# The value projection of groups 1 to 7 as seven block products

**Trace summary.** How to read it: one execution, slowest core, us unless ns; L and a number is a source line. 1 busy time by engine, 2 the same in 40 slices (tenths; PEclk the granted TensorE clock), 3 DMA queues, 4 the chain that set the end, 5 groups by cost and what they waited for, 6 DMA issues and landing times.

```text
span 1645.4 us, 27135 instructions
## 1 busy us (share of the span) xinstructions
PE 1615.8 (98%) x9276; PEld 1223.5 (74%) x9276; DVE 748.0 (45%) x1962; ACT 459.7 (28%) x957; POOL 610.3 (37%) x1003
## 2 busy tenths in 40 slices
PE   9999999999999999999989999999999999999996
PEld 6767676767767676766677878787877878888885
DVE  4457575666657575766412232323323333323323
ACT  2515151513325151514111222222212222222222
POOL 1101111111102011011243464646566576677766
PEclk9999999999999999999989999999999999999998
DMA  9631706143341507064588688888797888889981
GB/s 277 214 140 66 255 0 206 49 138 117 101 154 54 201 3 239 1 208 147 210 308 282 258 297 303 298 297 300 287 344 293 325 318 308 334 314 343 342 310 58
DMA packets 165527, 357.84 MB, mean 217 GB/s; under 512 B 37574, under 2 KB 40551, under 8 KB 162536
## 3 DMA queue, kind: packets, MB, share of 16 engines
q1 hardware_dynamic: 131528, 303.11, 52.1%
q0 software_dynamic: 33952, 54.10, 9.2%
HBM read 329.43 MB, written 68.89 MB: 242 GB/s over the span
## 4 chain that ended last, share of the span: by engine, by line
PE 92%; SPq 2%; DMA 2%; DVE 1%; issue 1%; ACT 0%; POOL 0%; POOLq 0%; DVEq 0%; ACTq 0%
PE ps L1130 31%; PE ps L896 19%; PE ps L1208 13%; PE ps L990 10%; PE ps L924 6%; PE ps L1142 3%; PE ps L1111 3%; PE ps L977 3%; PE ps L1026 1%; PE ps L1035 1%; PE ps L954 1%; PE ps L937 1%; PE ps L881 1%; DMA acc_rows<-gate_sb 1%; SPq L445 1%
## 5 line engine op out<-in xcount | busy, mean ns | idle before, releaser
L386 POOL TENSOR_TENSOR pad<-mhalf 128x1 f32<-128x1 f32 x292 | 108.9, 373 | 881.5 <-DVE vmv L1521 252.2
L1130 PE MATMUL ps<-w_out_sb,w_in_sb 128*128 128x128 f32 (+4 forms) x3072 | 394.1, 288 | 4.1 <-issue 4.1
L1130 PEld LDWEIGHTS ps<-w_out_sb,w_in_sb 128*128 128x128 f32 x3072 | 383.8, 192 | 15.4 <-issue 15.1
L896 PE MATMUL ps<-cols_sb,w_in_sb 128*128 128x256 f32 (+1 forms) x1728 | 359.6, 368 | 0.0
L896 PEld LDWEIGHTS ps<-cols_sb,w_in_sb 128*128 128x128 f32 x1728 | 311.8, 190 | 44.7 <-issue 6.5
L1771 DVE TENSOR_TENSOR w_out_sb<-ps,w_out_sb 128x128 f32<-128x128 f32 (+4 forms) x128 | 39.2, 307 | 356.8 <-ACT w_out_sb L1384 356.7
L1384 ACT ACTIVATE w_out_sb<-ps 128x156 f32<-128x156 f32 (+4 forms) x124 | 36.1, 291 | 443.8 <-PE ps L1130 443.8
L1130 PE MATMUL ps<-w_out_sb,rows_sb 128*128 128x156 f32 (+4 forms) x1024 | 137.3, 287 | 0.0
L1130 PEld LDWEIGHTS ps<-w_out_sb,rows_sb 128*128 128x128 f32 x1024 | 131.3, 191 | 0.0
L990 PE MATMUL ps<-w_out_sb,cols_sb 128*128 128x512 f32 x280 | 122.5, 592 | 0.0
L924 PE MATMUL ps<-w_in_sb,cols_sb 128*128 128x512 f32 x272 | 122.3, 599 | 0.0
(11 more groups left out here) (283 smaller groups left out, 1970.8 us busy)
## 6 DMA issues: line engine op xcount, KB each, us to landing
w_in_sb<-in_w_gate SPq DMA_DIRECT2D x32, 2048.0 KB, 8.7
w_in_sb<-in_w_up SPq DMA_DIRECT2D x16, 2048.0 KB, 17.1
w_in_sb<-in_w_down SPq DMA_DIRECT2D x16, 2048.0 KB
rows_sb<-in_w_up SPq DMA_DIRECT2D x16, 2048.0 KB, 17.0
cols_sb<-in_w_down SPq DMA_DIRECT2D x16, 2048.0 KB, 13.1
w_out_sb<-in_w_out SPq DMA_DIRECT2D x28, 1024.0 KB, 6.5
w_out_sb<-w_mixed SPq DMA_DIRECT2D x20, 1024.0 KB, 5.9
rows_sb<-in_x SPq DMA_DIRECT2D x34, 512.0 KB, 4.3
```

Source lines behind the costliest of these rows:

```text
L386: return eng.tensor_tensor(pad[:, n:n + 1], mhalf[:, 0:1], mhalf[:, 0:1], ALU.mult)
L896: mm = pe.matmul(bank[:, cc * n:(cc + 1) * n], w_in_v[:, k, col:col + P], hT[:, k, 0:n], start=(k == 0), stop=(k == KD - 1))
L1130: mm = pe.matmul(bank[:, m * CH:m * CH + size], w[:, k, f * P:(f + 1) * P], xTm[:, k, 0:size], start=(k == 0), stop=(k == KD - 1))
```

**Old kernel.**

| what | value |
|---|---|
| median of 3 runs | 1646.01 us (1645.38 to 1646.88) |
| the profiled execution's own time | 1646.96 us |
| its span in the trace | 1645.4 us |
| granted TensorE clock, mean | 0.989 |
| TensorE matmul busy | 1615.8 us, 98% |
| TensorE weight load busy | 1223.5 us, 74% |
| VectorE busy | 748.0 us, 45% |
| ScalarE busy | 459.7 us, 28% |
| GpSimd busy | 610.3 us, 37% |
| chain that ended last | 92% TensorE matmuls |
| lines 896 / 924 in that chain | 19% / 6% of the span |

**Task.**

```python
h = rms_norm(x, lp['norm1_g'])            # x is N x 1024
z = h @ lp['w_in']                        # w_in is 1024 x 2048
u_a = z[..., :D_A]                        # D_A = 512
v_a = z[..., D_A:2 * D_A]
x_b = z[..., 2 * D_A:2 * D_A + D_B]
g_b = z[..., 2 * D_A + D_B:]
vn = group_layer_norm(v_a, ...)           # four groups of 128 columns
out_a = u_a * (w_s @ vn + b)              # per 128-frame chunk and column group
...                                       # out_b: causal conv, RG-LRU, gelu(g_b)
x = x + concat(out_a, out_b) @ lp['w_out']
x = x + hier_moe(rms_norm(x, lp['norm2_g']))
```

**Modification.** In groups 1 to 7 the value product (256 rows of `hT`, 1024 deep, 512 columns of weights) is cut in two by depth and in two by columns or rows, and computed as seven products of 128 rows, depth 512 and 256 columns in place of eight. `value_weights` forms three sums of weight blocks in group 0 and overwrites one block of `w_in` in place (it is loaded again before the group `last`); the three sums are stored in DRAM and loaded into `gate_sb` at the end of each group of the loop. `input_sums` forms four sums of input blocks on VectorE between the second and the third channel block of the convolution. `values` is the new TensorE part, and `value_sums` combines the seven results on VectorE into `vn`, after which the statistics read `vn` in SBUF, not the PSUM bank. ScalarE copies the first product out of PSUM. Two more bank uses, `v2` and `v3`, enter the rotation of PSUM banks. The declarations of the new semaphores and of the DRAM array `v_weight_sums` are left out here.

```diff
@@ -86,6 +86,7 @@
         jobs += [f"h2T{t}a", f"h2T{t}b"] if t < prev else []
     jobs += (["lg0"] if prev else []) + ["v0"] + (["lp1"] if prev > 1 else [])
     jobs += [f"v{t}" for t in range(1, tiles)] + (["lg1"] if prev > 1 else [])
+    jobs += [] if plain else ["v2", "v3"]
     jobs += [f"ga{c}" for c in range(NC)] + ["gg0", "gg1"] + (["pf"] if prev else [])
     jobs += [f"s{t}" for t in range(tiles)] + ["u0", "u1"]
     jobs += [f"xT{j}" for j in range(4)] if ahead else []
@@ -156,8 +158,11 @@
         gate_m = sb("gate_sb", [P, 4, NC, G])
         aT, qT, gt = (gate_m[:, i] for i in range(3))
         sS = xcT
+        v_w = [w_in_v[:, 4 * i:4 * i + 4, DA + G * j:DA + G * j + G] for j in range(2) for i in range(2)]
+        h_k = [hT[:, 4 * i:4 * i + 4, P * j:P * j + P] for i in range(2) for j in range(2)]
         sums = gate_m[:, 3].rearrange("p a b -> p (a b)").rearrange("p (s k n) -> p s k n", s=2, k=4)
         gS = sb("gS", [P, NC, G])
+        h_sum = ri[:].rearrange("p a b c -> p (a b c)").rearrange("p (s k n) -> p s k n", s=4, k=4)
         vn = sb("vn", [P, GT, DA])
         g1b = sb("g1b", [P, D])
         g2b = sb("g2b", [P, D])
...
@@ -500,6 +513,14 @@
                     if t == 0:
                         wait_full(sp, seg, it, "xT3")
                     load_x(g + 2, t, xa, xa_loaded)
+                if seg == "first":
+                    for i, n in enumerate((1, 2, 4)):
+                        sp.wait_ge(vw_ready, n)
+                        sp.dma_start(v_sums[i], gate_f[:, 4 * G * i:4 * G * i + 4 * G]).then_inc(vw_loaded, 16)
+                if seg == "final":
+                    wait_full(sp, seg, it, "v3")
+                    sp.dma_start(v_w[2], win[:, 0:4, DA + G:2 * DA]).then_inc(v_back, 16)
+
                 def store_x1(t, job):
                     wait_out(sp, seg, it, job)
                     sp.dma_start(rows(acc, g, t)[:, 0:D], xr[:, t]).then_inc(acc_stored[t], 16)
@@ -523,6 +544,9 @@
                     wait_full(sp, seg, it, "p7")
                     load_q(2, quarter(0, 0))
                     store_x1(1, "p7")
+                    if seg == "loop":
+                        for i in range(3):
+                            sp.dma_start(gate_f[:, 4 * G * i:4 * G * i + 4 * G], v_sums[i]).then_inc(vw_loaded, 16)
                 else:
                     for t in range(tiles):
                         store_x1(t, f"o{t}1")
@@ -914,7 +938,11 @@
                 if prev > 0:
                     fold_halves(seg, it, 0)
                 first_use(w1_loaded[1], 16)
-                for t in range(tiles):
+                if seg == "last":
+                    pe.wait_ge(v_back, 16)
+                if seg in ("loop", "final"):
+                    values(seg, it, g)
+                for t in range(0 if seg in ("loop", "final") else tiles):
                     bank = wait_free(pe, seg, it, f"v{t}")
                     for k in range(KD):
                         if t == 1 and prev > 1 and k == 0:
@@ -982,6 +1010,27 @@
                 if ahead:
                     wait_out(pe, seg, it, "xT3")
 
+            def values(seg, it, g):
+
+                def product(bank, lo, lhs, w):
+                    for k in range(4):
+                        mm = pe.matmul(bank[:, lo:lo + G], lhs[:, k, :], w[:, k, :], start=(k == 0), stop=(k == 3))
+                    return mm
+
+                bank = [wait_free(pe, seg, it, f"v{i}") for i in range(2)]
+                product(bank[0], 0, h_k[0], v_w[0]).then_inc(v_one, 1)
+                halves(seg, it, 1)
+                product(bank[1], 0, h_k[2], v_w[1])
+                pe.wait_ge(h_sum_ready, 4 * g)
+                pe.wait_ge(vw_loaded, 48 * g)
+                product(bank[1], G, h_sum[:, 1], qT).then_inc(full(seg, "v1"), 1)
+                fold_halves(seg, it, 1)
+                product(bank[0], G, h_sum[:, 2], v_w[2]).then_inc(full(seg, "v0"), 1)
+                bank = [wait_free(pe, seg, it, f"v{i}") for i in (2, 3)]
+                product(bank[0], 0, h_sum[:, 0], aT).then_inc(full(seg, "v2"), 1)
+                product(bank[1], 0, h_sum[:, 3], v_w[3])
+                product(bank[1], G, h_k[3], gt).then_inc(full(seg, "v3"), 1)
+
             def products(seg, it, g):
 
                 def product(job, lhs, s):
@@ -1275,8 +1324,16 @@
                     ins.then_inc(read(seg, f"xb{p}"), 1)
                 if prev > 0:
                     halves(seg, it, 0)
+                def keep():
+
+                    act.wait_ge(v_one, g)
+                    nc.scalar.copy(gS[:, 0], ps[JOBS.bank(seg, "v0")][:, 0:G]).then_inc(v_kept, 1)
+
+                strassen = seg in ("loop", "final")
                 if prev > 1:
                     h2_columns(seg, it, 1, g - 1, squares(g - 1, "x1", prev - 1) + 1)
+                    if strassen:
+                        keep()
                     halves(seg, it, 1)
 
                 def next_squares():
@@ -1313,6 +1370,8 @@
                     if p:
                         act.wait_ge(q_ready, g + 1)
                         nc.scalar.activation(qT[:, :, 0:n], qT[:, :, 0:n], ACT.Sqrt, scale=-1.0).then_inc(gain_ready, 1)
+                    if strassen and p == 0:
+                        wait_out(act, seg, it, "v3")
                     bank = wait_full(act, seg, it, f"gg{p}")
                     v = bank[:, 0:2 * n].rearrange("p (c n) -> p c n", c=2)
                     nc.scalar.copy(gS[:, 2 * p:2 * p + 2, 0:n], v)
@@ -1489,6 +1548,8 @@
                 start_m(g * MAIN)
 
                 for c in range(NC):
+                    if c == 2 and seg in ("loop", "final"):
+                        input_sums(g)
                     if c % 2 == 0:
                         wait_out(dve, seg, it, f"xb{c // 2}")
                     if seg == "last":
@@ -1511,10 +1572,17 @@
                 if seg == "first":
                     dve.wait_ge(const_dma, 16 * N_CONST)
 
+                strassen = seg in ("loop", "final")
+                if strassen:
+                    value_sums(seg, it, g)
                 for t in range(tiles):
-                    bank = wait_full(dve, seg, it, f"v{t}")
+                    if strassen:
+                        cols = [vn[:, t, c * P:(c + 1) * P] for c in range(NC)]
+                    else:
+                        bank = wait_full(dve, seg, it, f"v{t}")
+                        cols = [bank[:, c * P:(c + 1) * P] for c in range(NC)]
                     for c in range(NC):
-                        ins = V.bn_stats(vst[:, t, c, :], bank[:, c * P:(c + 1) * P])
+                        ins = V.bn_stats(vst[:, t, c, :], cols[c])
                     link(ins)
                     carry(dve)
                     for c in range(NC):
@@ -1522,12 +1590,15 @@
                     ins.then_inc(var_ready, 1)
                     dve.wait_ge(vrs_ready, g * GT + t + 1)
                     for c in range(NC):
-                        ins = V.tensor_scalar(vn[:, t, c * P:(c + 1) * P], bank[:, c * P:(c + 1) * P],
+                        ins = V.tensor_scalar(vn[:, t, c * P:(c + 1) * P], cols[c],
                                               vmv[:, t, c, 0:1], vrs[:, t, c:c + 1], ALU.subtract, ALU.mult)
-                    ins.then_inc(read(seg, f"v{t}"), 1)
+                    ins.then_inc(v_even if strassen else read(seg, f"v{t}"), 1)
                     if t == 0 and prev > 1:
                         choose(seg, it, 1, g - 1)
-                    wait_out(dve, seg, it, f"v{t}")
+                    if strassen:
+                        dve.wait_ge(v_even, 2 * g - 1 + t)
+                    else:
+                        wait_out(dve, seg, it, f"v{t}")
                     link(V.tensor_tensor(vn[:, t], vn[:, t], lngb[:], ALU.mult))
                     V.tensor_tensor(vn[:, t], vn[:, t], lnbb[:], ALU.add).then_inc(vn_ready, 1)
                 wait_out(dve, seg, it, f"ga{NC - 1}")
@@ -1606,6 +1677,8 @@
 
                 if seg != "last":
                     mixer_a()
+                if seg == "first":
+                    value_weights()
                 if seg in ("loop", "final"):
                     a1, a2 = catT[:, 0:4], catT[:, 4:8]
                     wait_out(dve, seg, it, "u1")
@@ -1669,6 +1742,50 @@
                                            op0=ALU.mult, op1=ALU.mult).then_inc(h2_ready[t], 1)
                 if seg == "first":
                     assert main[1] == MAIN, main[1]
+
+            def value_weights():
+
+                wait_full(dve, "first", 0, "v1")
+                V.tensor_tensor(aT, v_w[2], v_w[3], ALU.add).then_inc(vw_ready, 1)
+                dve.wait_ge(vw_ready, 1)
+                dve.wait_ge(cat_ready, 1)
+                V.tensor_tensor(qT, aT, v_w[0], ALU.subtract).then_inc(vw_ready, 1)
+                V.tensor_tensor(v_w[2], v_w[0], v_w[2], ALU.subtract).then_inc(vw_ready, 1)
+                dve.wait_ge(vw_ready, 2)
```

(43 more changed lines are left out.)

**Estimate beforehand.** TensorE was taken to bound the groups; its saving against VectorE's later chain left each of six loop groups 1.2 us late, about 7 us, with the final group even. Forecast 1653 us, range 1643 to 1663 us.

**Effect.** Change in run time: +0.66%.

The changed kernel takes 1656.45 us, the median of 5 runs (1653.63 to 1659.82), beside 1646.88 us for the kernel before in the same comparison (5 runs). The ratio is 1.0066 with a 95% interval of 1.0054 to 1.0077: the change makes the kernel slower, by about 9.6 us. The profiled execution took 1659.82 us, the longest of the five, with a span of 1658.2 us, so differences read from its trace come out a little above those of the medians.

The account below looks back on a forecast made before the run.

Parts of the forecast that it names:

- TensorE saves 1.7 to 2.1 us a group: Value products on TensorE: 56 instructions, 12.4 us, replace two tiles of about 14.5 us; 12 to 15 us over seven groups.
- The four sums of input blocks on VectorE fall into an idle stretch: VectorE before the second convolution block: four input sums of about 0.7 us each fit into idle time.
- the reloads stay off the path: Reloads of weight sums have over 15 us to land and should not delay the kernel.
- The statistics start 7.3 us later: VectorE value statistics: they wait for the seventh product, near 490.7, plus a 0.7 us sum, so near 491.5 instead of 484.16.
- Two idle times in which VectorE waited for ScalarE: VectorE's chain after the statistics: waits of 0.80 and 3.39 us for ScalarE absorb 4.2 us of the delay.
- About 3.1 us are left over at the input rows: VectorE's input rows for the next group: done at 525.3 instead of 522.2, 3.1 us later.
- TensorE waits about 3 us at the transposes: TensorE before the next group's input transposes: they could start at 522.2, but it waits about 3 us for the input rows.
- not 1.2: End of each loop group on TensorE: forecast 1.2 us late after the wait at the transposes.
- the sign, the place and the range: Whole kernel: slower by over 0.2% (chance 0.68), through TensorE waiting at the transposes, within 1643 to 1663 us.
- The sum of about 7 us in the forecast: Six loop groups, each ending 1.2 us late, make about 7 us; the final group comes out even.
- the strongest case against the forecast: VectorE's chain closes up some 2.5 us more, TensorE's gain wins, kernel near 1638 us; faster by over 0.2% had chance 0.13.

**Why the prediction was right, and which term it lacked.**

The main cause, shown: the seventh product must be finished before any statistics of the values can begin. That makes VectorE's chain end 2.1 us after the moment at which TensorE wants the scaled input rows of the next group, and TensorE, idle that long, then works at half clock for a while and loses 1.8 us more. Both together outweigh the 1.65 us a group that the seven products save. With the statistics of the first value tile started ahead of the last result sum, and every operation kept, the time from one loop group to the next fell from 91.94 to 87.95 us. With the input rows of the changed kernel moved ahead of two steps of the gelu, and nothing else, the wait went to 0 and the kernel took 1639.05 us in place of 1656.45. The same move in the kernel before changed nothing (ratio 0.9998, 0.9988 to 1.0008).

- TensorE saves 1.7 to 2.1 us a group by 56 instructions of 256 columns in place of 32 of 512. Measured 1.65 us, by the stretch of the value products (15.36 to 13.71 us) and by the time from one loop group to the next with no wait (89.60 to 87.95 us). Right but for 0.05 us under the low edge.
- The four sums of input blocks on VectorE fall into an idle stretch and the reloads stay off the path. Right: with all nine sums cut to 8 columns the wait fell by only 0.54 us, and TensorE never waited for a weight sum. A sum of 512 columns took what was forecast, 0.69 us. The Trainium skill, "VectorE: DVE Perf Modes", section "The TRN2 errata — SBUF-src ops pay a fixed extra latency per instruction", gives a 32-bit sum of two tensors as (N + 151) / 0.96 ns, which makes an estimated 691 ns at 512 columns and 424 ns at 256. This case's trace agrees, with medians of 686 to 692 ns and of 415 to 425 ns for the result sums.
- The statistics start 7.3 us later. Measured 7.47 us. Two idle times in which VectorE waited for ScalarE, 4.2 us together, absorb part. Right: both are gone after. About 3.1 us are left over at the input rows. Measured 2.28 us: normalising from SBUF was quicker than from PSUM, with a median of 342 ns for 402 on each of eight operations a group, and the second routing step no longer waited.
- TensorE waits about 3 us at the transposes. Measured 2.09 us. The place was right, and the forecast was 1 us too large. Without the clock's part a group ends about 0.65 us late, not 1.2, by the time from one group to the next with the wait in place and the clock held (90.25 for 89.60 us).
- What the forecast left out is the granted clock. It counted the wait as idle time only. Behind the wait the clock was 0.64 in the mean over 4.8 us, and transposes and products took 1.79 us longer. With two small matmuls put into the wait, which leave 1.63 us of it, that part was gone: the time of a group went from 91.94 to 90.25 us and the kernel from 1656.45 to 1648.61 us. The Trainium skill, "TensorE: Matmul & The Clock Gate", section "Terms", puts the penalty at the throttled time times the share of the clock that is missing; by that rule 3.5 us at half clock cost an estimated 1.7 us, and the trace, with 1.79 us, agrees.

So the sign, the place and the range came out. The sum of about 7 us in the forecast had a wait that was 1 us too large in each group and lacked a clock term of 1.8 us. These two misses pull in opposite directions, and that the sum came as near as it did is in part luck. The measured 9.6 us by medians, and 12.8 us between the two profiled spans, need both corrections. In the strongest case against the forecast VectorE's chain closes up by 2.5 us more, the gain wins and the kernel ends near 1638 us. That is what moving the input rows did: they were done 2.5 us earlier, and the kernel took 1639.05 us, 7.4 us under the kernel before by medians.

**What to carry to other kernels.**

A block product with fewer multiplications pays on TensorE at once, but its results come out together at the end. Ask which engine lived on the first result while the second was computed, and follow its chain to the next thing that TensorE waits for. If the chain ends late, first look for an operation on it that TensorE wants soon and that doesn't need the rest: moving it adds no work. Here it brought a new wait of 0.64 us a group and still turned +0.7% into -0.5%. Price a TensorE wait of a couple of microseconds at more than its own length (here 2.09 us of waiting cost 3.9), and if it can't be removed, a little throwaway work inside it may keep the clock up.

**What the runs showed of the hardware.**

Idle time of TensorE of 2.09 us was followed by the lower clock in all six loop groups of the profiled execution, at a cost of 1.8 us each time. Idle times of 1.55 us (sums cut short) and of 1.63 us (two filling matmuls) were followed by none, in six groups of six each. I had expected the loss to grow with the wait; at this place it went from nothing at 1.63 us to its full size at 2.09. In these runs TensorE was busy without a gap for tens of microseconds before each wait. Where the slow stretch falls behind the wait also drifts: in the first loop group it lay in the transposes (3.63 us, then 10.51 us for the products), in the sixth mostly in the products (2.57 and 11.59 us), with the same sum. Lengths between 1.63 and 2.09 us were not tried.

The length of the idle time alone does not decide. Behind the last group of frames every kernel here has the same idle time of 0.83 us, and behind it sixteen matmul instructions of only 36 columns (1.95 us) and then a row of 48 of 128 columns. In three of the eight profiled executions, the kernel before among them, that row took 7.23 us, and in the other five, the changed kernel among them, 5.60 us. In the kernel before the granted clock was 0.50 from 785 to 787 us, within this row. With its input rows moved, which changes nothing at this place, the kernel before took 5.60 us. So behind other work a lower clock can follow a much shorter idle time, in one execution and not in another. What tells the cases apart is not shown.
